# Gate stage with the comparison row in PSUM and GpSimd gating four of eight tokens; the first tile's half lists ranked in the query stage; the attention bias loaded in the projection stage

### What is the reference?

```python
def peer_ffn(xn, wq, keys, u_tab, v_tab):            # per token block
    q = (xb @ wq).reshape(TB, PK_HEADS, 2, PK_HALF)                    # 8 heads, 2 halves
    s = jnp.einsum('thcd,hcnd->thcn', q, keys)                         # 128 keys in each half
    sv, si = lax.top_k(s, PK_TOPK)                                     # half lists, 16 each
    cand = sv[:, :, 0, :, None] + sv[:, :, 1, None, :]                 # 256 pairs of a head
    cidx = si[:, :, 0, :, None] * PK_NKEYS + si[:, :, 1, None, :]
    tv, ti = lax.top_k(cand, PK_TOPK)
    eidx = jnp.take_along_axis(cidx, ti, axis=-1)                      # 128 experts of a token
    gate = jax.nn.softmax(tv, axis=-1)
    act = jax.nn.gelu(jnp.einsum('td,tjd->tj', xb, u_tab[eidx]))
    return jnp.einsum('tj,tjd->td', gate * act, v_tab[eidx])

# differential attention: a bias of the distance between key and query, shared by all layers
bias = jnp.transpose(rel_bias[t5_bucket(rel)], (2, 0, 1))
s = jnp.einsum('bqhcd,bkhcd->bchqk', qi, k) * scale + bias
```

### Which lines change?

Four things. In the gate stage one comparison over all eight tokens and both matrices replaces the comparison of six tokens, the comparison of two tokens for the first matrix, and the two fused comparisons with gating; the row of 0..127 is read from PSUM, where one matmul puts it. Of the eight gatings ScalarE keeps tokens 4 to 7, and GpSimd does tokens 0 to 3 in one operation. In the query stage a fourth list is ranked in each of the 16 half columns, that of tile 0, which before was ranked in the dense blocks 0 to 3; the rest of the routing of tile 0 begins in block 0 instead of 4, and the gathers of rows are spread over slightly more blocks. The bias tables are loaded from their scratch in the projection stage of each layer, not once in the first stage.

```diff
...
@@ -329,8 +329,2 @@
                 sp.wait_ge(rel_out, 16)
-                for h in range(H):
-                    sp.dma_start(bias_p[:, h, :], bass.AP(rd.tensor, h * RP + 127, [[H * RP - 1, P], [1, 512]])).then_inc(rel_in, 16)
-                    for c in range(2):
-                        r = h * 32 + c * 8
-                        sp.dma_start(bias_s[r:r + 8, :], bass.AP(rd.tensor, h * RP + 255, [[H * RP - 1, 8], [1, PAST + NEW]])).then_inc(rel_in, 16)
-                sp.wait_ge(rel_in, 12 * 16)
                 sp.wait_ge(x_in, 32)
@@ -351,6 +345,2 @@
                     dve.tensor_tensor(r4[:, h, 512:REL], ps[:, 2 * h + 1, 0:REL - 512], fut[:, 512:REL], ALU.add).then_inc(rel_row, 1)
-                dve.wait_ge(rel_in, 12 * 16)
-                for b in range(NSEQ):
-                    last = dve.tensor_copy(bias_own[:, b, b * NEW:(b + 1) * NEW], bias_s[:, PAST:PAST + NEW])
-                last.then_inc(own_ready, 1)
 
...
@@ -517,2 +507,8 @@
                             sp.dma_start(raw[:, g % 2, :, 0:w], w_in_view[:, :, c0:c0 + w]).then_inc(w_sem[g % 2], 16)
+                    rd = t["rel_scratch"]
+                    for h in range(H):
+                        sp.dma_start(bias_p[:, h, :], bass.AP(rd.tensor, h * RP + 127, [[H * RP - 1, P], [1, 512]])).then_inc(bias_in, 16)
+                        for c in range(2):
+                            r = h * 32 + c * 8
+                            sp.dma_start(bias_s[r:r + 8, :], bass.AP(rd.tensor, h * RP + 255, [[H * RP - 1, 8], [1, PAST + NEW]])).then_inc(bias_in, 16)
                     sp.wait_ge(tail_ready, 1)
@@ -717,2 +713,6 @@
                     dve.sem_inc(tail_ready, 1)
+                    dve.wait_ge(bias_in, 12 * 16)
+                    for b in range(NSEQ):
+                        st.did(dve.tensor_copy(bias_own[:, b, b * NEW:(b + 1) * NEW], bias_s[:, PAST:PAST + NEW]))
+                    st.settle()
 
@@ -1877,2 +1877,4 @@
             lists = arena[:, LISTS_AT:LISTS_AT + 256].rearrange("p (k h n) -> p k h n", k=2, h=PK_HEADS)
+            k_SV = arena[:, 13824:14080].rearrange("p (c n) -> p c n", c=16)
+            k_SI = arena[:, 23424:23680].bitcast(U32).rearrange("p (c n) -> p c n", c=16)
             with stage(nc, "keys_in", "wq_in0", "wq_in1", "hi_ready", "lo_ready", "q_done", "q_out", "s_done", "s_out", "v_steps", "ranked") as (
@@ -1958,4 +1960,6 @@
 
-                        for i in range(3):
-                            v, n, sc = SV[:, i, c], SI[:, i, c], SC[:, c % 2, i]
+                        if step == 0:
+                            dve.wait_ge(s_out, 3 * c + 2)
+                        for i in range(4):
+                            v, n, sc = (SV[:, i, c], SI[:, i, c], SC[:, c % 2, i]) if i < 3 else (k_SV[:, c], k_SI[:, c], kept[0][:, c])
                             st.did((lambda: dve.max(v[:, 0:8], sc),
@@ -2011,3 +2015,3 @@
             OCT = 8
-            OWN = 2
+            HELD = 4
             NOCT = GTOK // OCT
@@ -2018,2 +2022,3 @@
             kbase = C("kbase").bitcast(U32)
+            iota_ps = ps[:, 1, 0:P]
             route = rest[:, 1536:2688].rearrange("p (k i n) -> p k i n", k=3, i=3)
...
@@ -2062,2 +2067,3 @@
                     pe.sem_inc(g_out, 4)
+                    pe.matmul(iota_ps, C("ident"), C("iota"), start=True, stop=True).then_inc(iota_in, 1)
                     turn(0)
@@ -2069,3 +2075,3 @@
                                 pe.wait_ge(b_ready, o + 1)
-                                pe.wait_ge(own_ready, o + 1)
+                                pe.wait_ge(held_ready, o + 1)
                                 for k in range(OCT):
@@ -2086,3 +2092,3 @@
                         act.wait_ge(onehots_ready, o + 1)
-                        for k in range(OWN, OCT):
+                        for k in range(HELD, OCT):
                             b = ABs[o % NAB][:, 1, k]
@@ -2124,10 +2130,5 @@
                                 dve.wait_ge(g_done, 2 * (o - NAB + 1))
-                            ab, t0 = ABs[o % NAB], o * OCT
-                            dve.tensor_tensor(ab[:, :, OWN:OCT], bc(bc(C("iota"), 1, OCT - OWN), 1, 2), bc(routeT[:, 0:2, t0 + OWN:t0 + OCT], 3, P),
+                            dve.tensor_tensor(ABs[o % NAB], bc(bc(iota_ps, 1, OCT), 1, 2), bc(routeT[:, 0:2, o * OCT:(o + 1) * OCT], 3, P),
                                               ALU.is_equal).then_inc(onehots_ready, 1)
-                            dve.tensor_tensor(ab[:, 0, 0:OWN], bc(C("iota"), 1, OWN), bc(routeT[:, 0, t0:t0 + OWN], 2, P), ALU.is_equal)
-                            for k in range(OWN):
-                                last = dve.tensor_scalar(ab[:, 1, k], C("iota"), routeT[:, 1, t0 + k:t0 + k + 1], routeT[:, 2, t0 + k:t0 + k + 1],
-                                                         ALU.is_equal, ALU.mult)
-                            last.then_inc(own_ready, 1)
+
                     def late(part):
@@ -2183,2 +2184,3 @@
                                              bc(sums[:, 1].rearrange("p (i h) -> p i h", i=3), 3, TOPK), ALU.mult))
+                    dve.wait_ge(iota_in, 1)
                     for n in range(3):
@@ -2205,2 +2207,9 @@
 
+                @block.gpsimd
+                def _(pool):
+                    for o in range(NOCT):
+                        pool.wait_ge(onehots_ready, o + 1)
+                        held = ABs[o % NAB][:, 1, 0:HELD]
+                        pool.tensor_tensor(held, held, bc(routeT[:, 2, o * OCT:o * OCT + HELD], 2, P), ALU.mult).then_inc(held_ready, 1)
+
                 @block.sync
@@ -2248,4 +2257,2 @@
             small_ = arena[:, LISTS_AT:LISTS_AT + 1024]
-            k_SV = small_[:, 0:256].rearrange("p (c n) -> p c n", c=16)
-            k_SI = small_[:, 256:512].bitcast(U32).rearrange("p (c n) -> p c n", c=16)
             k_SIk = small_[:, 512:768].bitcast(U32).rearrange("p (h c n) -> p h c n", h=PK_HEADS, c=2)
@@ -2263,5 +2270,6 @@
             SLOTS_OF = (P // 2, P)
-            ACT_AT = (32, 70)
-            FOLD_AT = 90
-            ROW_PLAN = (("u", 0, 6, 16, 8), ("u", 0, 16, 32, 56), ("u", 1, 32, 70, 128), ("v", 0, 70, 89, 64), ("v", 1, 89, 127, 128))
+            ACT_AT = (26, 66)
+            FOLD_AT = 87
+            WIDE_AT = 12
+            ROW_PLAN = (("u", 0, 4, WIDE_AT, 16), ("u", 0, WIDE_AT, 26, 48), ("u", 1, 26, 66, 128), ("v", 0, 66, 86, 64), ("v", 1, 86, 127, 128))
             rows_at = [[] for _ in range(BLOCKS)]
@@ -2275,3 +2283,3 @@
                         fetches.append((kind, k, j0 + j))
-            first_wide = min(n for n, f in enumerate(fetches) if f[1] == 1)
+            first_wide = min(n for b in range(WIDE_AT, BLOCKS) for n in rows_at[b])
             slot_of = [n % EARLY if n < first_wide else (n - first_wide) % RING for n in range(len(fetches))]
@@ -2371,6 +2379,6 @@
                             c_hi_of(b + 1, (b + 1) % 2)
-                        if b == 3:
+                        if b == 2:
                             act.wait_ge(x_rows, 1)
                             act.dma_start(near_x[LATE][upper], near_x[LATE][lower]).then_inc(packed, 16)
-                        if b == 10:
+                        if b == 6:
                             act.wait_ge(k_shifted, 1)
@@ -2476,8 +2484,3 @@
 
-                        if part < 4:
-                            for step in range(5):
-                                for c in range(4 * part, 4 * part + 4):
-                                    best_of(kept[0][:, c], k_SV[:, c], k_SI[:, c], step)
-                                nr.settle()
-                        elif part == 4:
+                        if part == 4:
                             v = k_SV.rearrange("p (h c) n -> p h c n", c=2)
@@ -2525,3 +2528,3 @@
                         due = rows_at[b]
-                        if b == 2:
+                        if b == 1:
                             dve.wait_ge(row_in, 16)
@@ -2531,3 +2534,3 @@
                             nr.link(dve.scalar_tensor_tensor(near_x[0], x_sb[:, 0, :], stat[:, 24:25], near_x[0], ALU.mult, ALU.mult))
-                        if b == 6:
+                        if b == 4:
                             dve.wait_ge(packed, 16)
@@ -2558,4 +2561,4 @@
                             row(n)
-                        if b <= 13:
-                            routing(b)
+                        if b <= 9:
+                            routing(b + 4)
                     dve.wait_ge(o_done, BLOCKS)
```

More of the change, by code:

```diff
@@ L313, in trunk @@
         r4 = slot(3, 3)[:, 0:H * RP].rearrange("p (h n) -> p h n", h=H)
-        with stage(nc, "consts_in", "x_in", "steps", "rel_copied", "rel_mm", "rel_row", "rel_out", "rel_in", "own_ready") as (
-                block, consts_in, x_in, steps_, rel_copied, rel_mm, rel_row, rel_out, rel_in, own_ready):
+        with stage(nc, "consts_in", "x_in", "steps", "rel_copied", "rel_mm", "rel_row", "rel_out") as (
+                block, consts_in, x_in, steps_, rel_copied, rel_mm, rel_row, rel_out):
```

(8 more changed lines are left out.)

### What does the profiler show before the change?

The page is one execution under the profiler, slowest core; times in us unless marked ns, Lnnn a source line. Parts: engine busy times, 40 slices in busy tenths (PEclk is TensorE's granted clock), DMA queues, the critical chain, the costliest instruction groups (busy, mean ns, idle before and its releaser), DMA issues. The chain is left out here.

```text
span 4315.7 us, 76165 instructions
## 1 busy us (share of the span) xinstructions
PE 3775.3 (87%) x29462; PEld 3465.3 (80%) x29462; DVE 3115.2 (72%) x5963; ACT 1510.7 (35%) x2732; POOL 1254.4 (29%) x858
## 2 busy tenths in 40 slices
PE   6976878946999999999989768788579999999998
PEld 6965867935898899999889568687468888999997
DVE  5565433797878788888864744338978778888987
ACT  2243202357333333333332431122673333333332
POOL 1300201200046444555323002021000454455542
PEclk9987978979999999999989888699799999999999
DMA  3211012114589999999731300121255899999996
GB/s 127 79 58 48 3 42 76 40 79 192 193 302 376 366 363 357 365 369 361 267 93 60 102 4 13 51 67 30 98 219 180 316 378 350 353 367 371 362 359 261
DMA packets 362602, 873.86 MB, mean 202 GB/s; under 512 B 25792, under 2 KB 180224, under 8 KB 358368
## 3 DMA queue, kind: packets, MB, share of 16 engines
q0 software_dynamic: 110592, 402.70, 23.7%
q1 hardware_dynamic: 215136, 334.61, 23.3%
q10 hardware_dynamic: 36608, 133.19, 8.6%
HBM read 807.64 MB, written 61.58 MB: 201 GB/s over the span
## 5 line engine op out<-in xcount | busy, mean ns | idle before, releaser
L2414 PE MATMUL ps<-w_split,c_split 128*128 128x512 f32 x4608 | 1096.6, 391 | 4.6 <-DVE c_split L2452 4.6
L175 PE MATMUL ps<-x_split,w_split 128*128 128x384 f32 (+1 forms) x3104 | 1011.2, 326 | 62.2 <-DVE w_split L2436 41.0
L177 PE MATMUL ps<-x_split,w_split 128*128 128x384 f32 (+1 forms) x3104 | 1005.5, 324 | 0.0
L176 PE MATMUL ps<-x_split,w_split 128*128 128x384 f32 (+1 forms) x3104 | 1004.2, 324 | 0.0
L2414 PEld LDWEIGHTS ps<-w_split,c_split 128*128 128x128 f32 x4608 | 860.8, 188 | 176.8 <-DVE c_split L2452 6.4
L175 PEld LDWEIGHTS ps<-x_split,w_split 128*128 128x128 f32 x3104 | 589.6, 190 | 84.2 <-DVE w_split L2436 23.3
L176 PEld LDWEIGHTS ps<-x_split,w_split 128*128 128x128 f32 x3104 | 589.4, 190 | 9.3
L177 PEld LDWEIGHTS ps<-x_split,w_split 128*128 128x128 f32 x3104 | 588.8, 190 | 0.0
L2459 DVE CUSTOM_DVE_ANT_0 arena<-arena 128x1024 f32<-128x1024 f32 x384 | 468.0, 1219 | 39.0 <-DMA arena<-pk_u_rows,arena 33.6
L2465 DVE SCALAR_TENSOR_TENSOR x_sb<-arena,x_sb 128x1024 f32<-128x1024 f32 x384 | 490.7, 1278 | 0.2
L2440 DVE TENSOR_TENSOR w_split<-arena,w_split 128x1024 fp32r<-128x1024 f32 x256 | 314.6, 1229 | 203.2 <-ACT w_split L2339 201.0
(11 more groups left out here) (429 smaller groups left out, 5440.1 us busy)
## 6 DMA issues: line engine op xcount, KB each, us to landing
arena<-pk_u SPq DMA_DIRECT2D x256, 512.0 KB, 6.9
arena<-pk_v ACTq DMA_DIRECT2D x252, 512.0 KB, 7.6
g_scratch<-arena SPq DMA_DIRECT2D x24, 2048.0 KB, 6.3
arena<-w_in SPq DMA_DIRECT2D x28, 1024.0 KB, 5.4
arena<-g_scratch SPq DMA_DIRECT2D x32, 768.0 KB, 17.0
x_split<-g_scratch SPq DMA_DIRECT2D x32, 768.0 KB, 15.5
arena<-pk_wq SPq DMA_DIRECT2D x16, 1024.0 KB, 6.6
arena<-cache_k SPq DMA_DIRECT2D x32, 256.0 KB, 3.5
```

What stands on the lines that cost most here:

```text
L175: pe.matmul(out, lhi, rhi, start=(n == 0), stop=False)
L176: pe.matmul(out, lhi, rlo, start=False, stop=False)
L177: last = pe.matmul(out, llo, rhi, start=False, stop=(n == len(terms) - 1))
L2414: done = pe.matmul(ps[:, 1 + 2 * j + n, :], c_of[hc], vs[:, s, hv, n * 512:(n + 1) * 512], start=first and m == 0, stop=last and m == 2, s ...
```

### How long did it take before?

| | |
|---|---|
| median of 3 runs | 4331.14 us (4321.25 to 4345.02) |
| profiled execution, its own time | 4317.53 us |
| its span | 4315.7 us |
| busy: TensorE, VectorE, ScalarE, GpSimd | 87%, 72%, 35%, 29% of the span |
| GpSimd's 128x2048 subtraction (L388), mean of one | 4.6 us |
| gate stage, first layer: 900 to 960 us | TensorE 37.95, VectorE 56.78, ScalarE 45.02 us busy |
| gate stage, first layer: 1020 to 1060 us | TensorE 30.85, VectorE 37.92, ScalarE 38.61 us busy |
| early dense blocks, 1080 to 1188 us | TensorE 104.73, VectorE 91.06 us busy |
| a later stretch of dense blocks, 1620 to 1728 us | TensorE 108.00, VectorE 94.59 us busy, DMA share 0.97 |

### What did the forecast say?

It took VectorE, with its lookups and late lists, to set the gate stage's pace after the change. Terms -26 - 7.5 + 2 + 6 - 8 gave about -34 us, hence 4298 us, range 4274 to 4322 us.

### Faster or slower?

New time over old: 0.9895, so faster.

The changed kernel took 4281.66 us (median of 4 runs, 4278.15 to 4286.66), the kernel before 4329.48 us (4 runs): the ratio is 0.9895, 95% interval 0.9875 to 0.9916. That is about 45 us less, 36 to 54 us by the interval; the two medians lie 47.8 us apart. The profiled executions have spans of 4276.3 and 4315.7 us, 39.4 us apart.

A forecast was written before the change was run, and what follows sets the result against it.

The forecast's parts named there:

- sum of -34 us: Whole kernel: gate stage -26, start -7.5, bias copies +2, query stage +6, dense stage -8 us, giving 4298 us.
- The gate stage, forecast at 26 us by VectorE's work alone: Gate stage: VectorE sets the pace after the change, 48 x 0.27 us = 13 us less per layer, 26 us in all.
- The comparison of 2048 elements: Gate stage, VectorE: extrapolated from the two old comparison rows to 2.3 us, about 2.25 us in a row.
- GpSimd's multiplication, forecast at 1.2 us: Gate stage: 512 elements, scaled from a 128x2048 subtraction of 4.6 us to about 1.2 us, so GpSimd stays ahead.
- The danger that was named and not understood: Gate stage: multiplication and comparison cannot read the same memory at once, 96 x 1.2 us more on VectorE, 4412 us; slower 0.06.
- The start, forecast at 7.5 us: First stage no longer waits for the bias: first load at 21.6 us to the copies' end, about 7.5 us saved once.
- The copies inside the layers: Bias loads are hidden later; eight small copies in each layer cost some 1 us, +2 us in the sum.
- The query stage, forecast at 3 us per layer: First tile's ranking adds 20 us per layer, mostly fitting VectorE's 17.6 us wait; about 3 us exposed, +6 us in all.
- The dense stage, forecast at -4 us per layer: Dense blocks lose the 20 us of ranking at their start and have slightly fewer gathered rows each, -8 us in all.

### Why was the prediction right?

**Direction and size.** It forecast 4298 us (4274 to 4322) from a sum of -34 us. The kernel took 4281.66 us against 4329.48 us, ratio 0.9895, about 45 us less (36 to 54 us by the 95% interval), so the gain is larger than the sum; the two profiled spans differ by 39.4 us. The main cause of the gain is the shorter gate stage: with that stage alone put back as it was, the kernel took 4312.32 us, ratio 0.9961, and the stretch from the first comparison to the last gate matmul went from 149.8 to 164.7 us in each layer, 29.8 us in all. Between the kernel before and the changed one this stretch differs by 28.4 us of the 39.4 us.

**The gate stage, forecast at 26 us by VectorE's work alone.** The comparison of 2048 elements was forecast at 2.3 us and 2.25 us in a row; it takes 2.28 us, 2.20 us in a row. The stage became 14.3 us shorter per layer, against 13 us in the sum. That VectorE sets the pace after the change is right: it waits there only between tiles, 9 us in all, for ScalarE's eviction of the transposed lists. GpSimd's multiplication, forecast at 1.2 us, takes 1.04 us, and TensorE waits for it 1.5 us in all. The step from there to the saving is only half right. The forecast had ScalarE at 2.9 us for eight tokens and VectorE at 2.5 us, and then counted VectorE's 2.5 us as the time before. Before the change ScalarE waited for VectorE's comparisons mostly in the first two tiles, where VectorE has other work besides (28.5 us in all), but in the last tile VectorE had a pitch of 2.52 us for eight tokens and ScalarE the slower one, 2.71 us. With VectorE's single comparison and six gatings on ScalarE, the stretch is 157.6 us instead of the 164.7 us with the whole stage put back: VectorE's part alone brings 7 us per layer, and taking two gatings off ScalarE the other 8 us. What relieving ScalarE brings without the single comparison was not measured cleanly. The stretch was 165.3 and 167.5 us in two such kernels, no gain, but VectorE's own pitch was 2.63 us in one, where its small fused comparisons read the row from PSUM (0.40 us each instead of 0.34 us), and 2.70 us in the other, where they read it from SBUF beside GpSimd (0.43 us). Taking that excess off, 48 times 0.11 and 0.18 us, gives an estimate of 159 to 160 us, a gain of some 5 us.

**The danger that was named and not understood.** The forecast put the slower side at 4412 us, if GpSimd's multiplication and VectorE's comparison cannot read the same memory at once, and took it as a matter of chance. This is the step that failed, though it cost the forecast nothing, since the danger did not come: it did not ask where the comparison's inputs lie. The exclusion is real, and it is the row's place in PSUM that avoids it. With the row read from SBUF and nothing else changed, GpSimd's multiplication goes from a median of 1.04 us to 3.02 us, the gate stretch to 175.0 us, and the profiled span to 4322.8 us: 11 us per layer longer in this stage than the kernel before the change, so the whole gain of the stage and more hangs on that operand. The price in the forecast, 1.2 us for each of 96 octets or 115 us, was too large: the measured loss is 50 us, 25.2 us per layer. GpSimd is held more than VectorE: VectorE's comparison has a median of 2.28 us as before and a maximum of 3.13 us. VectorE is busy for 157.5 us of the stretch instead of 138.3 us, which is most of the loss; how much the four buffers between the engines hide was not tested. The Trainium skill, "GPSIMD Engine Reference", section "1. Specifications", lists this contention for VectorE instructions with two SBUF inputs; both VectorE's lookups with two SBUF inputs in the changed kernel, behind which the multiplication took 3.02 instead of 1.04 us, and the kernel with the row in SBUF agree.

**The start, forecast at 7.5 us.** The first work of the layer begins at 22.96 us instead of 30.28 us, 7.3 us earlier. The copies inside the layers were forecast at 1 us each and take 0.67 us.

**The query stage, forecast at 3 us per layer.** The ranking of a fourth list per half column was put at 20 us of VectorE, most of it hidden in waits for scores. The stretch from the first eviction of queries to the first comparison grew from 158.7 to 161.6 us in the first layer and to 161.5 us in the second. The forecast read VectorE's wait there as 17.6 us, but that row begins at 780 us, some 40 us into the stage: the whole wait was 44.5 us, and is 27.0 us after the change. From 780 us on it fell from 17.6 to 3.3 us. So most of the 20 us fit, as forecast, and the room that was left lies almost all ahead of 780 us (23.7 us).

**The dense stage, forecast at -4 us per layer.** From first to last output matmul it is 1.0 and 8.8 us shorter. The part at its beginning is half as argued: TensorE's idle 2.6 us in the first sixteenth are gone, but 2.8 us appear in the second, where it idled nothing before. The slightly thinner plan of gathered rows does not remove the later hole of TensorE, 6.3 us in a sixteenth of the stage, where a load of expert weights is late; it lies earlier. More traces carry the size than these two: with the old ranking and plan the stage took 1067.0 to 1074.6 us in four layers (two kernels), with the new ones 1062.5 to 1066.4 us in twelve layers (six kernels with the same dense stage). The means are 1070.6 and 1064.7 us, 5.9 us apart; less the 2.9 us of the query stage, ranking and plan gain some 3 us per layer. The timed runs do not show it: with both put back alone the kernel took 4293.12 us, ratio 0.9917 (0.9888 to 0.9945), which overlaps the changed kernel's.

**What no term had.** The span up to the first query is only 2.6 us shorter in layer 1, although the start gave 7.3 us, and layer 2 has 5.4 us less there without any term for it. Neither difference stands out. Seven kernels have the same code up to this point and begin their first layer at 22.8 to 23.5 us, yet they reach the first eviction of queries at 734.0 to 743.8 us (740.9 us in the kernel before), and in layer 2 the same stretch takes 722.8 to 733.2 us (728.2 us in the kernel before). In layer 2 the shortest had a mean granted clock of TensorE of 0.86 and the longest 0.84, with the same count of matmuls; that the clock is the cause is likely and not isolated by a run. So the 7.3 us of the start are seen at the start and not in the span, and of the 39.4 us between the two spans the 8.0 us of these stretches are no firm gain. That the forecast's terms and the spans agree as well as they do is in part luck.

### What carries over to other kernels?

Before giving GpSimd work beside VectorE, look at the operands and not only at the lengths: a VectorE operation with two inputs in SBUF held GpSimd's multiplication until its end (3.02 us instead of 1.04 us), and one constant input moved to PSUM by a single matmul ended that, at no cost to the large comparison (2.28 us either way) but at 0.06 us for each small fused one. Where two engines are nearly level, relieve both, and try each alone: here VectorE's relief alone was worth half, and ScalarE's alone could not be had without slowing VectorE. Before reading a gain off two spans, see how far stretches with the same code scatter: here by up to 10 us. The place of a stall can move with a schedule while its size stays, so compare all the stretches and not only the one where it used to be.

### What did the runs show of the hardware that was not expected?

- Beside GpSimd's multiplications, the 128x2048 comparison has a median of 2.28 us with its constant row in PSUM and the same with it in SBUF, but a maximum of 2.29 and 3.13 us. The fused comparison of 128x128 takes 0.34 us from SBUF with GpSimd idle (331 to 345 ns), 0.40 us from PSUM whether GpSimd multiplies at that moment or not (396 to 406 ns), and 0.33 to 0.53 us from SBUF beside GpSimd.
- With two inputs in SBUF and comparisons back to back, GpSimd's multiplication of 1.04 us was held for up to 8.77 us. VectorE's comparison was at most 3.13 us long.
- VectorE can be the one that pays: a 128x64 multiplication with two inputs in SBUF went from 0.23 us in the kernel before to 0.72 us in the changed one, where GpSimd was multiplying:

```profile
1023.35 1.04 POOL L2213 TENSOR_TENSOR arena<-arena 128x512 f32<-128x512 f32 x1 [1.16 <-DVE arena L2131]
...
1023.75 0.72 DVE L2174 TENSOR_TENSOR arena<-arena 128x64 f32<-128x64 f32 x1
```

- Two inputs are not needed for that. A copy of 64x128 from SBUF to SBUF, with one input, took 0.23 us in the kernel before and 1.05 us in the changed one, and ended 0.08 us after the multiplication that GpSimd had begun just before it. A 128x64 operation with a constant went from 0.19 to 1.03 us in the same way. First the kernel before, then the changed one:

```profile
931.77 0.23 DVE L2137 COPY arena<-arena 64x128 f32<-64x128 f32 x1
...
928.87 1.04 POOL L2213 TENSOR_TENSOR arena<-arena 128x512 f32<-128x512 f32 x1 [1.16 <-DVE arena L2131]
928.94 1.05 DVE L2138 COPY arena<-arena 64x128 f32<-64x128 f32 x1
```
